# The product of probabilities and values as three rounded passes

### What does this kernel compute?

```python
def gqa_attend(q, k, v):
    s = jnp.einsum('bkgqd,bksd->bkgqs', q, k, preferred_element_type=jnp.float32) * HEAD_DIM ** -0.5
    p = jax.nn.softmax(s, axis=-1)
    return jnp.einsum('bkgqs,bksd->bkgqd', p.astype(v.dtype), v)
...
    k_all = jnp.concatenate([kc, kl], axis=2)
    v_all = jnp.concatenate([vc, vl], axis=2)
...
    if need_ctx:                                   # layer 0 only
        oc = gqa_attend(qc.reshape(b, ATT_KV_HEADS, ATT_GROUP, nc, HEAD_DIM), kc, vc)
```

### What was edited?

The values and the transposed probabilities are each split into a part rounded to fp32r and the rest. ScalarE writes `av` and `probT` rounded, as it copied them before; VectorE subtracts these from the PSUM that they came from and writes `av_low` and `probT_low`. `probT_low` lies over `prob` of the same item, `av_low` over the decay weights. The product makes three rounded passes for each tile of keys and waits for VectorE's part. The load of `cond` is moved behind the last item, since `av_low` lies in its place.

```diff
-        av = at("av", M + 16, [P, TOK // P, AKV * HD])
+        av = at("av", M + 16, [P, TOK // P, AKV * HD], F32R)
+        av_low = at("av_low", C + 2, [P, TOK // P, AKV * HD], F32R)
...
-        probT = [at(f"probT{i}", M + 12 + 2 * i, [P, TOK // P, SEQ]) for i in range(2)]
+        probT = [at(f"probT{i}", M + 12 + 2 * i, [P, TOK // P, SEQ], F32R) for i in range(2)]
+        probT_low = [at(f"probT_low{i}", M + 8 + 2 * i, [P, TOK // P, SEQ], F32R) for i in range(2)]
...
                     if b == 0:
-                        pool.wait_ge(s_arope, A_TILES)
+                        pool.wait_ge(s_alo, 2 * AQ)
                         pool.dma_start(cond[:], crow).then_inc(s_crow, 16)
...  (ScalarE)
                 elif name == "akv":
-                    A_(av[:], pair_.rearrange("p a (b c) -> p (a b) c", c=256), ACT.Copy).then_inc(done, 1)
+                    A_(av[:], pair_.rearrange("p a (b c) -> p (a b) c", c=256), ACT.Copy).then_inc(s_avh, 1)
...  (VectorE)
+                elif name == "akv" and i == 1:
+                    dve.wait_ge(s_avh, l + 1)
+                    V.tensor_tensor(av_low[:], pair_.rearrange("p a (b c) -> p (a b) c", c=256), av[:].bitcast(F32),
+                                    ALU.subtract).then_inc(done, 1)
...
+                def probT_lo(k):
+                    g, b = items[k][1], k % 2
+                    dve.wait_ge(s_ptc, n0 + k + 1)
+                    V.tensor_tensor(probT_low[b][:, 0:2 * g + 2],
+                                    ps[:, 6:8].rearrange("p a (b c) -> p (a b) c", c=SEQ)[:, 0:2 * g + 2],
+                                    probT[b][:, 0:2 * g + 2].bitcast(F32), ALU.subtract).then_inc(s_ptl, 1)
...
                     for k in ((first, first + 1) if l == 0 else (first,)):
                         if k + 1 < len(items):
                             row_max(k + 1)
+                        probT_lo(k)
                         if l == 0 and k == first and not even:
                             edge(v - 1)
...  (TensorE)
                 def att_out(k):
                     h, g = items[k]
                     b, kv = k % 2, h // (AQ // AKV)
-                    pe.wait_ge(s_ptc, n0 + k + 1)
+                    pe.wait_ge(s_ptl, n0 + k + 1)
                     for st in range(2 * g + 2):
-                        ins = mm(ps[:, 6, 0:SEQ], av[:, st, kv * HD:(kv + 1) * HD], probT[b][:, st, :],
-                                 start=st == 0, stop=st == 2 * g + 1)
+                        for a_, p_ in ((av, probT), (av, probT_low), (av_low, probT)):
+                            ins = mm(ps[:, 6, 0:SEQ], a_[:, st, kv * HD:(kv + 1) * HD], p_[b][:, st, :],
+                                     start=st == 0 and a_ is av and p_ is probT, stop=st == 2 * g + 1 and a_ is av_low)
                     ins.then_inc(s_av, 1)
```

More of the change, by code:

```diff
@@ L282, in build @@
         s_sc, s_nb, s_ex = sem("scores_done"), sem("neg_max_made"), sem("probs_exped")
-        s_pn, s_pt, s_ptc, s_av = sem("probs_normed"), sem("probs_transposed"), sem("probsT_copied"), sem("att_out_done")
+        s_pn, s_pt, s_ptc, s_av = sem("probs_normed"), sem("probs_transposed"), sem("probsT_hi_made"), sem("att_out_done")
+        s_ptl, s_avh, s_avl = sem("probsT_low_made"), sem("values_hi_made"), sem("values_low_made")
         s_ahi, s_alo = sem("att_hi"), sem("att_lo")
```

### Where does the old version spend its time?

One profiled execution on the slowest core, in us unless ns is written; L12 is line 12 of the kernel. 1 busy time (PEld: TensorE's weight loads), 2 busy tenths in 40 slices (PEclk: granted clock), 3 DMA queues, 4 the chain that ended last, 5 costly groups with the idle time before them and its releaser, 6 DMA issues.

```text
span 1924.9 us, 26001 instructions
## 1 busy us (share of the span) xinstructions
PE 1858.9 (97%) x10504; PEld 1545.5 (80%) x10504; DVE 1343.7 (70%) x1934; ACT 990.0 (51%) x1405; POOL 18.9 (1%) x51
## 2 busy tenths in 40 slices
PE   7999999999999999899999998999999999989998
PEld 4778777777778887578888885778778888979997
DVE  5666546635677887878888797756556688678864
ACT  4543345555665323554444236543446887466663
POOL 1000000000000000000000000000000000000000
PEclk9999999999999999999999999999999999999999
DMA  8211212223244555234444563222323554535653
GB/s 340 70 56 56 72 55 66 77 82 97 90 142 132 181 190 186 98 103 150 164 164 152 188 218 108 77 66 66 93 66 99 155 162 150 183 114 186 181 182 120
DMA packets 68374, 247.17 MB, mean 128 GB/s; under 512 B 7696, under 2 KB 8736, under 8 KB 68128
## 3 DMA queue, kind: packets, MB, share of 16 engines
q1 hardware_dynamic: 65600, 235.96, 37.0%
q0 software_dynamic: 2080, 7.47, 1.3%
q10 hardware_dynamic: 576, 2.10, 0.3%
HBM read 244.44 MB, written 1.05 MB: 128 GB/s over the span
## 4 chain that ended last, share of the span: by engine, by line
PE 72%; DVE 18%; ACT 6%; issue 3%; POOL 0%; ACTq 0%; DVEq 0%; POOLq 0%
PE ps L1499 53%; DVE wlo L842 5%; PE ps L1489 4%; PE ps L1529 2%; DVE fa L892 2%; ACT whi L443 2%; PE ps L1774 2%; PE ps L1869 2%; PE ps L1795 1%; DVE state L1225 1%; PE ps L1707 1%; PE ps L1685 1%; DVE xc L892 1%; PE ps L1786 1%; PE ps L1646 1%
## 5 line engine op out<-in xcount | busy, mean ns | idle before, releaser
L842 DVE TENSOR_TENSOR wlo<-wraw,whi 128x1024 fp32r<-128x1024 f32 x352 | 429.5, 1222 | 235.0 <-ACT whi L443 234.6
L443 ACT ACTIVATE whi<-wraw 128x1024 fp32r<-128x1024 f32 x352 | 370.3, 1054 | 221.8 <-PE ps L1499 208.9
L1499 PE MATMUL ps<-hh,whi 128*128 128x512 f32 (+1 forms) x1632 | 369.3, 348 | 7.3 <-DVE fa L892 3.2
L1499 PE MATMUL ps<-hl,whi 128*128 128x512 f32 (+1 forms) x1632 | 366.0, 346 | 0.0
L1499 PE MATMUL ps<-hh,wlo 128*128 128x512 f32 (+1 forms) x1632 | 335.1, 346 | 1.9 <-DVE wlo L842 1.9
L1499 PEld LDWEIGHTS ps<-hh,whi 128*128 128x128 f32 x1632 | 269.6, 190 | 49.1 <-issue 9.1
L1499 PEld LDWEIGHTS ps<-hl,whi 128*128 128x128 f32 x1632 | 271.2, 190 | 37.6 <-issue 1.6
L1499 PEld LDWEIGHTS ps<-hh,wlo 128*128 128x128 f32 x1632 | 262.7, 190 | 41.1 <-issue 4.4
L870 DVE SCALAR_TENSOR_TENSOR ps<-wada,cond 128x1024 f32<-128x1024 f32 x144 | 173.4, 1246 | 0.0
L892 DVE SCALAR_TENSOR_TENSOR fa<-ps,par,fa 128x510 f32<-128x510 f32 (+1 forms) x176 | 100.1, 610 | 17.2 <-ACT fa L522 15.7
L1499 PE MATMUL ps<-bh,whi 128*128 128x512 f32 (+1 forms) x384 | 88.7, 353 | 0.0
(11 more groups left out here) (300 smaller groups left out, 2592.7 us busy)
## 6 DMA issues: line engine op xcount, KB each, us to landing
wraw<-in_weights SPq DMA_DIRECT2D x352, 512.0 KB, 3.6
wada<-in_w_ada_rows SPq DMA_DIRECT2D x80, 512.0 KB, 3.5
ada_first<-in_w_ada SPq DMA_DIRECT2D x14, 512.0 KB, 16.3
wgate<-in_w_gate POOLq DMA_DIRECT2D x16, 256.0 KB, 2.9
x<-in_xt ACTq DMA_DIRECT2D x2, 512.0 KB, 7.7
x<-in_xt SPq DMA_DIRECT2D x2, 512.0 KB, 7.1
ada_first<-in_w_ada ACTq DMA_DIRECT2D x2, 512.0 KB, 12.5
wdec<-in_w_dec POOLq DMA_DIRECT2D x2, 512.0 KB, 4.8
```

The source lines that it names most:

```text
L443: A_(whi[u % HI][:], wraw[RING_W[u] % RAW][:], ACT.Copy).then_inc(s_hi, 1)
L842: V.tensor_tensor(wlo[s][:], wraw[s][:], whi[u % HI][:].bitcast(F32), ALU.subtract).then_inc(s_lo, 1)
L1499: ins = mm(dst[:, r, c:], w[:, kk, r * P:(r + 1) * P], x_[:, UK * h + kk, c:], start=h == 0 and k in (0, 2) and kk == 0, stop=h == m - 1 a ...
```

### How long did it take before?

| | |
|---|---|
| time, median of 3 runs | 1924.03 us (1923.77 to 1925.73) |
| span of the profiled execution | 1924.9 us |
| TensorE (PE) busy | 1858.9 us, 97% |
| VectorE (DVE) busy | 1343.7 us, 70% |
| ScalarE (ACT) busy | 990.0 us, 51% |
| mean granted TensorE clock | 0.993 |
| chain that ended last, by engine | PE 72%, DVE 18%, ACT 6% |
| PE in 238 to 420 us (attention, layer 0) | 179.09 of 182 us busy |
| PE in 1390 to 1495 us (attention, layer 1, its later part) | 100.00 of 105 us busy |

### What was predicted before the run?

TensorE was taken to set the pace in each layer's attention, through a chain of waits from product to product. Sum: 1924.0 - 5.8 (faster product) + 7.2 (waits for VectorE) = 1925.4 us, range 1919.5 to 1930.5.

### What happened to the run time?

The edit hardly moved the run time (+0.27%).

The changed kernel takes 1930.12 us in the median of 12 runs (1927.32 to 1934.19); the kernel before, in as many runs beside it, 1925.97 us (1923.77 to 1927.43). The ratio is 1.0027, with a 95% interval of 1.0019 to 1.0035: slower by 5.2 us, between 3.7 and 6.7.

What follows compares the result with a forecast made beforehand.

Steps and rivals of the forecast that it cites:

- no measurable change as the likeliest case: Whole kernel: time within 0.2% of the kernel before, chance 0.57.
- slower as the second: Whole kernel: slower by over 0.2%, chance 0.27.
- a saving of 5.8 us: TensorE's attention product, both layers: three rounded passes at 0.36 us a key tile instead of 0.432, 80 tiles, 5.8 us less.
- a loss of 7.2 us: Attention, both layers: TensorE's waits for VectorE's subtractions over probabilities and values give back 7.2 us in all.
- the two heads in which VectorE comes late: Layer 0, after the convolution of the lx pairs: TensorE waits some 2.1 us in each of two heads, 4.2 us.
- The cases that fit narrowly: Attention where copy and subtraction, 2.3 us, just fit under projections of 2.76 us: about 1 us lost.
- One head of layer 1: Attention of layer 1: one head's product waits for VectorE's subtraction, 1 us lost.
- The values' subtraction: Both layers: VectorE's subtraction for the low part of the values costs 1 us.

### Why was the prediction right in the mechanism and wrong in the size?

**Main cause.** The changed kernel is 5.2 us slower (ratio 1.0027, interval 1.0019 to 1.0035) because TensorE's product now waits for a subtraction on VectorE, and where this wait is long the subtraction stands in VectorE's queue behind a convolution and a weight unit's low half. The dependence costs twice what the faster product saves: with the three passes kept and no subtraction, the kernel took 1919.59 us, 5.2 us less than before the change, so about 10.4 us are lost to it (1.0027 less 0.9973, of 1926 us; some 8 to 13, estimated from the two intervals). It is the waiting and not the work: with the subtraction made at its place but not waited for, the time was 1919.76 us. For 4.8 us of the loss the order of the queue is shown to be the reason: with the convolution and the low half put behind the subtraction in heads 2 and 3 of layer 0, the full change took 1925.86 us, which is the time before the change within the noise (1.0002, 0.9993 to 1.0010) and 4.8 us less than as it stood (some 2.5 to 7). The other 5.6 us no run took away. The trace of that kernel still has 2.9 us of waits ahead of the product, 2.4 of them in head 5 of layer 1, behind such a convolution too.

**The forecast.** It was 1925.4 us, with no measurable change as the likeliest case and slower as the second. The time fell into its range, 1919.5 to 1930.5, near the upper end; the sum began from 1924.0 us, and beside the changed kernel the one before took 1925.97. It had a saving of 5.8 us and a loss of 7.2 us, 1.4 us more in all. The mechanism was right, a wait for a subtraction that comes late. The step that failed is the size of the loss, 7.2 us against 10.4 by the runs, and in it above all the term for the two heads in which VectorE comes late: forecast 4.2 us, 6.1 in the traces. The fall of TensorE's clock behind a wait was put at nothing.

**The saving, forecast 5.8 us.** It was worked out as 80 key tiles of 0.432 us as a plain product against three passes of 0.12. The pace held: passes of 256 columns start 0.11 to 0.12 us apart, and four tiles take 1.43 us in place of 1.73. The runs gave 5.2 us with an interval of 3.1 to 7.1. The Trainium skill, "FP8 and Floating Point Precision", section "TensorE Precision Notes", says that true float32 goes through the array in four passes. The trace comes near: 0.432 us a tile is 3.6 times the 0.12 of one rounded pass.

**The two late heads, forecast 4.2 us.** They were forecast as two waits of some 2.1 us. Their place and length were right: they were read off the trace before the change, where the row maxima that stand ahead of the subtraction began 0.05 us ahead of the product in the chain of waits, and both waits were 2.00 us long. What was left out is what else a wait does. From the product of head 2's context to that of head 4's, the changed kernel's trace loses 5.3 us on the one before, where the trace with the three passes and no subtraction gains 0.8 (there the product's start moves from 1.11 to 0.28 us later than before the change): 6.1 us. Of these 4.0 are the two waits. Behind the first the mean granted clock was 0.59 from 301.2 to 304.6 us, most of it at 1.2 GHz, and product and projections took 1.6 us longer than behind the equal wait of the next head, where the clock stayed at 2.4 GHz. The other 0.5 is that a product behind a wait takes 1.70 us in the chain of waits and not 1.43. Taking both waits away was worth 4.8 us in the runs; that interval holds 4.2 as well as 6.1.

**The other terms, forecast 3 us.** The cases that fit narrowly were put at 1 us, and outside the two late heads layer 0 lost 1.0 us in the same two traces; two products waited there, 0.21 and 0.29 us. One head of layer 1 was put at 1 us, and the attention of layer 1 lost 1.2. That is near by luck: the wait was 2.41 us, and by the next product 1.65 of the 2.6 us lost there had come back. The values' subtraction, put at 1 us, shows no cost: in the changed kernel's trace no engine waits for its two instructions of 1.22 us. The spans of the two profiled executions, with the full change and with the three passes and no subtraction, are 10.2 us apart (1929.6 and 1919.4). From the first product to the last within each of the two attention stages, 8.3 of these arise (a gain of 4.0 us on the kernel before without the subtraction, a loss of 4.3 with the full change). The other 1.9 arise behind the last product, where the changed kernel's execution has a stretch at the lower clock, from 1492 to 1497 us, and the other execution has none. The kernel before has such a stretch there too, from 1488 us, where no product waits for a subtraction; so this part can't be put down to these waits.

**What stays open.** Whether the clock falls behind a wait of 2 us in every execution wasn't tried. Of the four waits of 2 us or more in the two traces, with the change as it stood and with the convolution moved, two were followed by a fall and two were not. The mean granted clocks of all executions differ: 0.9918 over 12 of the changed kernel, 0.9922 over 11 with the convolution moved, 0.9933 over 7 with the three passes and no subtraction, and 0.9940 over 6 with the subtraction not waited for. Since 0.001 of 1926 us is 1.9 us, some 3 of the 10.4 us may be clock, by an estimate. That the waits bring the lower clock is not shown by this, and the changed kernel ran in another series than the other three.

### What carries over to other kernels?

When a product gets a new operand from another engine, price the queue of that engine at the moment of need and not the operation: 24 subtractions of up to 1.22 us were free when nobody waited for them, and with the wait they cost more than the whole gain. Look in the trace before for what stands ahead of the insertion point in that engine's program, head by head; moving one step in two of 24 items took back 4.8 of the 10.4 us. The step moved was the long neighbour, a convolution and a weight unit's low half, and no instruction became faster.

### What was unexpected of the hardware?

TensorE's granted clock fell from 1.00 to a mean of 0.59 from 301.2 to 304.6 us, right after TensorE had stood idle for 2.00 us and had been back at work for 0.6. 25 us later, behind an equal wait, it stayed at 1.00. In the kernel with the convolution moved, without the wait, it was 1.00 in the same stretch, and in that kernel it fell behind the wait of 2.40 us that was left in head 5 of layer 1:

```profile
301.00:305.00 4.00, 4.00 (x19) 3.33 (x18) 3.93 (x9) 0.84 (x1) 0.00 (x0) 1.00 0.21 83
...
1458.00:1463.00 5.00, 4.17 (x20) 4.05 (x21) 2.25 (x5) 2.29 (x7) 0.00 (x0) 0.66 0.20 82
```

In the changed kernel the same head waited 2.41 us, and there the clock stayed at 1.00 (1463.5 to 1466.9 us). The kernel before, whose product waits for no subtraction, has stretches at the lower clock as well, as from 780 to 830 us; what sets them off is not shown.
